# A two-layer decoder trunk: layer 0 in stages of 128, 128 and 256 tokens, and the state weights of both layers prepared together

**Profiler page.** One profiled execution on the slowest core, in us unless ns is written; L12 is line 12 of the kernel. 1 busy time (PEld: TensorE's weight loads), 2 busy tenths in 40 slices (PEclk: granted clock), 3 DMA queues, 4 the chain that ended last, 5 costly groups with the idle time before them and its releaser, 6 DMA issues.

```text
span 3421.2 us, 37138 instructions
## 1 busy us (share of the span) xinstructions
PE 2985.9 (87%) x10968; PEld 1932.0 (56%) x10968; DVE 2683.2 (78%) x6636; ACT 991.4 (29%) x2372; POOL 1037.7 (30%) x1082
## 2 busy tenths in 40 slices
PE   8998989889998989888999789889999777777775
PEld 7787757445776656454776456445776432223222
DVE  6566598889976988888967898888967988855556
ACT  2141234333211343333212243333211233322111
POOL 1000132333323233333223333333223333333332
PEclk9999999999999999889999899999999999999997
DMA  5345799999999999999999999999999999999997
GB/s 181 117 142 178 279 419 409 417 410 404 408 405 418 415 411 414 403 419 399 406 408 419 418 399 418 407 405 399 416 408 416 417 410 421 415 418 398 421 421 300
DMA packets 221510, 1299.15 MB, mean 380 GB/s; under 512 B 23872, under 2 KB 36544, under 8 KB 90112
## 3 DMA queue, kind: packets, MB, share of 16 engines
q0 software_dynamic: 150352, 1083.53, 77.2%
q1 hardware_dynamic: 62640, 209.06, 15.8%
q10 hardware_dynamic: 8320, 4.19, 0.4%
HBM read 1282.01 MB, written 14.68 MB: 379 GB/s over the span
## 4 chain that ended last, share of the span: by engine, by line
PE 46%; DMA 24%; DVE 22%; issue 5%; ACT 3%; POOL 0%; DVEq 0%; ACTq 0%; POOLq 0%
DMA heap<-table_uv,heap 24%; PE ps L974 20%; PE ps L1203 15%; DVE heap L2166 9%; PE ps L1135 4%; PE ps L1028 2%; DVE heap L1862 2%; PE ps L1079 1%; PE ps L1085 1%; ACT heap L1486 1%; DVE temp L2033 1%; PE ps L1097 1%; DVE heap L2177 1%; PE ps L1009 0%; DVE temp L1764 0%
## 5 line engine op out<-in xcount | busy, mean ns | idle before, releaser
L1203 PE MATMUL ps<-heap 128*128 128x512 f32 x2852 | 1437.1, 638 | 372.0 <-ACT heap L1486 351.7
L945 POOL DMA_INDIRECT heap<-table_uv,heap x1024 | 1006.4, 983 | 2011.2 <-PE ps L1203 1556.0
L2166 DVE CUSTOM_DVE_ANT_0 heap<-heap,ps 128x1024 f32<-128x1024 f32 x1016 | 1229.8, 1215 | 289.4 <-DMA heap<-table_uv,heap 284.2
L1203 PEld LDWEIGHTS ps<-heap 128*128 128x128 f32 x2852 | 536.7, 199 | 1049.5 <-ACT heap L1486 580.0
L974 PE MATMUL ps<-hT,ring 128*128 128x256 f32 x3840 | 871.0, 381 | 8.0 <-DVEq L2074 5.0
L974 PEld LDWEIGHTS ps<-hT,ring 128*128 128x128 f32 x3840 | 730.4, 191 | 170.2 <-issue 73.3
L1504 ACT ACTIVATE heap<-heap 128x2 f32<-128x2 f32 x512 | 104.0, 203 | 1314.2 <-DVE heap L2166 1309.3
L1862 DVE SCALAR_TENSOR_TENSOR heap<-heap 128x1024 f32<-128x1024 f32 x304 | 388.8, 1279 | 0.0
L1486 ACT ACTIVATE heap<-ident,heap 128x128 f32<-128x128 f32 x713 | 281.9, 396 | 304.1 <-DVE heap L2177 294.5
L2177 DVE SCALAR_TENSOR_TENSOR heap<-heap 128x2 f32<-128x2 f32 x512 | 110.1, 215 | 171.7 <-ACT heap L1504 162.9
L1135 PE MATMUL ps<-temp,ring 128*128 128x256 f32 x640 | 151.1, 385 | 10.4 <-DVE temp L2058 8.9
(11 more groups left out here) (266 smaller groups left out, 2398.8 us busy)
## 6 DMA issues: line engine op xcount, KB each, us to landing
ring<-weights SPq DMA_DIRECT2D x344, 512.0 KB, 8.7
ring<-ssm_par SPq DMA_DIRECT2D x36, 512.0 KB, 11.2
heap<-table_uv,heap POOLq DMA_INDIRECT x1024, 11.2
ssm_par<-heap POOLq DMA_DIRECT2D x12, 512.0 KB, 4.1
ring<-weights SPq DMA_DIRECT2D x20, 256.0 KB, 7.9
ssm_par<-heap ACTq DMA_DIRECT2D x8, 512.0 KB, 3.7
ssm_par<-heap POOLq DMA_DIRECT2D x8, 256.0 KB, 3.6
xT<-x_cm SPq DMA_DIRECT2D x2, 512.0 KB, 5.0
```

The source lines that it names most:

```text
L945: pool.indirect_dma_start(rows[:, j, :], None, table_uv, bass.IndirectOffsetOnAxis(expert[:, tile % 2, k:k + 1], 0)).then_inc(row_landed[j ...
L1203: mm = pe.matmul(ps[:, SUM_BANK + half, :], diag[:, PE_TURN[v] % DIAGS, :], rows[:, v % NR, D + half * 512:D + (half + 1) * 512], start=(k ...
L2166: dve.tensor_tensor_reduce(row, row, token, 1.0, 0.0, ALU.mult, ALU.add, act_st[:, g % WIDE, pick % GROUP:pick % GROUP + 1]).then_inc(dott ...
```

**Starting point.**

- median of 3 runs: 3428.85 us (3422.04 to 3429.51)
- span of the profiled execution: 3421.2 us
- busy: PE, DVE, ACT, POOL: 2985.9, 2683.2, 991.4, 1037.7 us
- moved by DMA: 1299.15 MB, mean 380 GB/s
- chain that ended last: PE 46%, DMA 24%, DVE 22%, issue 5%, ACT 3%

**Computes.**

```python
for l in range(DEPTH):                                   # DEPTH = 2
    h = rmsnorm(x, norm1_g[l])
    z = h @ w_in[l]
    u_pool, u_ssm, q, k, v, gate_logits = jnp.split(z, offsets, axis=-1)
    y_pool = pool_branch(u_pool, pool_w[l], pool_scale[l]) @ pool_proj[l]
    y_ssm = ssm_branch(u_ssm, ...) @ ssm_proj[l]         # diagonal complex scan over positions
    y_attn = attention_branch(q, k, v, positions) @ attn_proj[l]
    g = jax.nn.sigmoid(gate_logits).reshape(B, L, N_BRANCHES, D)
    merged = g[:, :, 0] * y_pool + g[:, :, 1] * y_ssm + g[:, :, 2] * y_attn
    x = x + merged @ w_out[l]
    h2 = rmsnorm(x, norm2_g[l])
    x = x + peer_ffn(h2, ...)                            # top 16 of 16,384 experts for each of 8 heads
return rmsnorm(x, final_g)

# in peer_ffn, for a chunk of tokens with expert numbers e and gates g:
a = jnp.einsum('cd,ckd->ck', hx, u_tab[e])
out = jnp.einsum('ck,ckd->cd', g * jax.nn.gelu(a), v_tab[e])
```

**Change tried.** Layer 0 is worked in three stages, of 128, 128 and 256 tokens; layer 1 keeps two of 256. A stage of 128 holds one tile. All buffers, matmuls and vector steps take the width of their stage, and the carried state of the scan, the pooling history and the input x are handed over between the three stages of layer 0. Poles, rates and the table of state rotations are computed for both layers in one go (steps twice as wide); input weights and powers stay one pass for each layer. The first stage's order is rearranged, and the planner gets weights by stage width and more conditions on when a step may be placed.

```diff
 N = 256
-STAGES = 2 * DEPTH
+SPANS = ((0, 0, 1), (0, 1, 1), (0, 2, 2), (1, 0, 2), (1, 2, 2))
+STAGES = len(SPANS)
+LAYER = [layer for layer, _, _ in SPANS]
+FROM = [at for _, at, _ in SPANS]
+HELD = [n for _, _, n in SPANS]
+WIDTH = [n * P for n in HELD]
+FIRST = [layer * NT + at for layer, at, _ in SPANS]
+STAGE_OF = [u for u, n in enumerate(HELD) for _ in range(n)]
+LATER = [at > 0 for at in FROM]
...
-    prep = ("pa", "pb", "pd", "ptb", "pca", "ptab")
-    out = [("squares", 0, 0), ("mean", 0, 0), ("pool_u", 0, 0), ("angles", 0), ("pool_u", 0, 1), ("windows", 0)]
-    out += [(kind, 0) for kind in prep]
-    out += [("q", 0, 0), ("q", 0, 1), ("q", 0, 2), ("k", 0, 0), ("k", 0, 1), ("k", 0, 2), ("masks", 0), ("v", 0, 0)]
     weigh = lambda layer: [("tb", layer, m, half) for m in range(4) for half in range(2)] + [("wt", layer, m) for m in range(4)]
-    att = [(T, h) for T in range(2) for h in range(SLOTS)]
-    fill = [[("v", 0, 1), ("v", 0, 2)], [("mix", 0, 0), ("mix", 0, 1)] + pair(0, 0), pair(1, 0), pair(2, 0), pair(3, 0),
-            [("ssm_u", 0, 0), ("ssm_u", 0, 1)], weigh(0)[:8], weigh(0)[8:10] + [("ssm_x", 0, 0), ("ssm_x", 0, 1)]]
+    out = [("squares", 0, 0), ("mean", 0, 0), ("pool_u", 0, 0), ("pool_u", 0, 1), ("angles", 0), ("pa", 0), ("windows", 0), ("pb", 0)]
+    out += [("q", 0, 0), ("q", 0, 1), ("q", 0, 2), ("pd", 0), ("ptb", 0), ("pca", 0), ("ptab", 0)]
+    out += [("k", 0, 0), ("k", 0, 1), ("k", 0, 2), ("masks", 0), ("v", 0, 0)]
+    att = [(0, h) for h in range(SLOTS)]
+    fill = [[("v", 0, 1), ("v", 0, 2), ("mix", 0, 0), ("mix", 0, 1)], pair(0, 0) + pair(1, 0), pair(2, 0) + pair(3, 0),
+            [("ssm_u", 0, 0), ("ssm_u", 0, 1)]]
     out += attention_order(0, att, fill)
-    out += [(kind, 1) for kind in prep]
-    out += pair(0, 2) + [("ssm_y", 0, 0), ("ssm_x", 0, 2), ("ssm_x", 0, 3)] + weigh(0)[10:] + pair(1, 2) + pair(2, 2)
-    out += [("ssm_y", 0, 1)] + pair(3, 2) + [(kind, 0, i) for i in range(2) for kind in ("glu_gate", "glu_val")]
-    for mm in range(4):
-        out += pair(mm, 1)
-    return out + weigh(1)[:10] + [("out", 0, i) for i in range(4)] + [("mean", 0, 1)] + weigh(1)[10:] + query_order(0)
+    out += pair(0, 2) + weigh(0)[:8] + pair(1, 2) + weigh(0)[8:] + [("pd", 1), ("ptb", 1)]
+    out += [("ssm_x", 0, 0), ("ssm_x", 0, 1)] + pair(2, 2) + [("ssm_y", 0, 0), ("ssm_x", 0, 2), ("ssm_x", 0, 3)] + pair(3, 2)
+    out += [("ssm_y", 0, 1), ("pca", 1)] + weigh(1)[:4] + [(kind, 0, i) for i in range(2) for kind in ("glu_gate", "glu_val")]
+    out += pair(0, 1) + pair(1, 1) + weigh(1)[4:8] + pair(2, 1) + pair(3, 1)
+    return out + [("out", 0, i) for i in range(4)] + weigh(1)[8:] + [("mean", 0, 1)] + query_order(0)
...
 def query_order(u):
 
-    out = []
+    out, tiles = [], [FIRST[u] + t for t in range(HELD[u])]
     for h in range(PH):
-        out += [("wq", u, h), ("score", u, h), ("top", 2 * u, h), ("settle", 2 * u, h)]
-    for h in range(PH):
-        out += [("top", 2 * u + 1, h), ("settle", 2 * u + 1, h)]
-    return out + [("htok", u, 1, half) for half in range(2)]
+        out += [("wq", u, h), ("score", u, h), ("top", tiles[0], h), ("settle", tiles[0], h)]
+    for tile in tiles[1:]:
+        for h in range(PH):
+            out += [("top", tile, h), ("settle", tile, h)]
+    return out + [("htok", u, tile, half) for tile in tiles if tile % 2 for half in range(2)]
...
-            def dense(item, b, names, src, rows_n=8, width=N, norm=None):
+            def dense(item, b, names, src, rows_n=8, norm=None):
 
 
                 u = item[1]
+                width = WIDTH[u]
                 for i, name in enumerate(names):
                     for k in range(rows_n):
                         if norm is not None and i == 0:
                             pe.wait_ge(normed, 9 * norm + k + 2)
-                        mm = pe.matmul(ps[:, b, i * width:(i + 1) * width], piece(u, name, k * P, P), src[:, k, :],
+                        mm = pe.matmul(ps[:, b, i * width:(i + 1) * width], piece(u, name, k * P, P), src[:, k, 0:width],
                                        start=(k == 0), stop=(k == rows_n - 1))
...
             def prep_poles(layer):
                 dt, x, decay, theta, kk, theta_c, tmp = (S(i) for i in range(1, 8))
-                a_re, a_im = vec[:, layer, V_ARE:V_ARE + PAIRS], vec[:, layer, V_AIM:V_AIM + PAIRS]
+                a_re, a_im = vec[:, :, V_ARE:V_ARE + PAIRS], vec[:, :, V_AIM:V_AIM + PAIRS]
...
-            def prep_table(layer):
+            def prep_table():
                 w_re, w_im, t0, t1 = S(21), S(22), S(23), S(24)
-                if layer:
-                    for k in (0, 6):
-                        dve.wait_ge(par_stored[k], 32 * layer)
+                f_re, f_im = (w.rearrange("p l g -> p (l g)") for w in (w_re, w_im))
...
                 for e in range(6):
-                    d = 1 << e
-                    t = [wide[:, i, 0:16 * d].rearrange("p (g c) -> p g c", c=d) for i in range(2)]
-                    yield from complex_scale(tab[:, 0, :, d:2 * d], tab[:, 1, :, d:2 * d], tab[:, 0, :, 0:d], tab[:, 1, :, 0:d],
-                                             w_re, w_im, t[0], t[1])
+                    d, per = 1 << e, DEPTH * PAIRS if e < 5 else PAIRS
+                    for g in range(0, DEPTH * PAIRS, per):
+                        t = [wide[:, i, 0:per * d].rearrange("p (g c) -> p g c", c=d) for i in range(2)]
+                        yield from complex_scale(tab[:, 0, g:g + per, d:2 * d], tab[:, 1, g:g + per, d:2 * d], tab[:, 0, g:g + per, 0:d],
+                                                 tab[:, 1, g:g + per, 0:d], f_re[:, g:g + per], f_im[:, g:g + per], t[0], t[1])
```

More of the change, by code:

```diff
@@ L148, in stage_order @@
             [("glu_gate", u, 1), ("glu_val", u, 1)], [("mix", u, 0), ("mix", u, 1)]]
+    each = len(fill) // len(att)
+    fill = [[item for part in fill[each * n:each * (n + 1)] for item in part] for n in range(len(att))]
     return out + attention_order(u, att, fill) + merge_order(u) + query_order(u)
@@ L193, in weight_of @@
+        return n, us * (share if kind not in ("v", "ssm_x", "ssm_y") else 1.0)
+    small = .12 if eng == "DVE" else .2
     if eng == "ACT":
-        return {"squares": (4, .6), "hload": (2, .6), "final": (4 if part == 0 else 1, .6), "mean": (1, .5), "ssm_u": (16, .29), "ssm_y": (16, .29), "q": (4, .6), "k": (4, .6),
+        n, us = {"squares": (4, .6), "hload": (2, .6), "final": (4 if part == 0 else 1, .6), "mean": (1, .5), "ssm_u": (16, .29), "ssm_y": (16, .29), "q": (4, .6), "k": (4, .6),
@@ L204, in final_part, with tokens_of @@
 def final_part(kind):
     return len(CHAIN[kind]) - 1
+def tokens_of(u):
+    return [(("htok", u, FIRST[u] + t, 1), 1) for t in range(HELD[u])]
 def prior(item):
@@ L212, in prior @@
     if kind == "squares":
-        home = [end("home", 2 * u - 4 + i, half) for i in range(2) for half in range(2)] if u >= 2 else []
-        return home + ([end("htok", u - 1, t, 1) for t in range(2)] if u else [])
+        home = [end("home", FIRST[u] - NT + i, half) for i in range(HELD[u]) for half in range(2)] if LAYER[u] else []
+        return home + (tokens_of(u - 1) + [end("wq", u - 1, PH - 1)] if u else [])
     if kind == "home":
@@ L217, in prior @@
     if kind == "final":
-        return [end("htok", STAGES - 1, t, 1) for t in range(2)] + ([end("final", u - 1)] if u else [])
+        return tokens_of(STAGES - 1) + ([end("final", u - 1)] if u else [])
     if kind == "mean":
@@ L221, in prior @@
     if kind == "ssm_x":
-        ready = [end("ssm_u", u, item[2] // 2)] + ([end("inject", u)] if u % 2 else [])
+        ready = [end("ssm_u", u, item[2] // 2)] + ([end("inject", u)] if LATER[u] else [])
         if u == 0:
@@ L230, in prior @@
     if kind == "att_s":
-        i = (2 * item[4] + item[3] // 2) // 2
-        return [end("q", u, i), end("k", u, i)] + ([end("masks", 0)] if u == 0 else [])
+        return [end(kind, u, i) for kind in ("q", "k") for i in range(3)] + ([end("masks", 0)] if u == 0 else [])
     if kind == "att_e":
@@ L246, in prior @@
         return {0: [end("mix", u, i) for i in range(2)], 1: [end("glu_val", u, i) for i in range(2)],
-                2: [end("att_o", u, 2 * (u % 2) + T, h) for T in range(2) for h in range(SLOTS)]}[item[3]]
+                2: [end("att_o", u, FROM[u] + T, h) for T in range(HELD[u]) for h in range(SLOTS)]}[item[3]]
     if kind == "out":
@@ L254, in prior @@
     if kind == "score":
-        if item[2] >= 4:
-            return [end("wq", u, item[2]), end("top", 2 * u, item[2] - 4)]
-        return [end("wq", u, item[2])] + ([end("top", 2 * u - 1, PH - 1)] if u else [])
+        if item[2] >= 4 and FIRST[u] % 2 == 0:
+            return [end("wq", u, item[2]), end("top", FIRST[u], item[2] - 4)]
+        return [end("wq", u, item[2])] + ([end("top", FIRST[u] - 1, PH - 1)] if u > 1 else [])
     if kind == "top":
-        return [end("score", u // 2, item[2])] + ([(("settle", u - 1, PH - 1), 0)] if u else [])
```

(124 more changed lines are left out.)

272 lines of the change are left out of this document (144 added, 128 removed).

**Effect.** Slower: a run takes 5.5% more time than it did.

The changed kernel takes 3614.94 us (3609.56 to 3617.37, 3 runs) against 3428.85 us: 1.0547 times the time of before, with a 95% interval of 1.0528 to 1.0565. That is 186 us slower, where 20 us faster was forecast. The span of the profiled execution is 3613.1 us, against 3421.2.

The account below looks back on a forecast made before the run. Transfers, full at 412 GB/s behind the first gather, were taken as the bound, so that gather's start and the bytes after it set the end: 3429 - 150 + 130 = 3409 us; predicted 3408 us, range 3370 to 3455.

Parts of the forecast that it names:

- TensorE's added work fits: Behind the first gather: the moved half stage adds about 170 us to TensorE's 2617, which still fits in the longer stretch.
- The sum: Whole kernel: 3429 us before, less 150 for the earlier first gather, plus 130 for re-read weights, gives 3409 us.
- The first term: Ahead of the first gather: half the token work goes, so gathers start at 235 us, 150 us earlier (200 to 265).
- The second term: Behind the first gather: a fifth stage reads weights again, about 52.7 MB, costing 128 us at 412 GB/s or 136.
- The way to slower that was named: First stage: state preparation and the weight ring hold it, first gather at 285 us, 3460 us in all; slower had 0.25.

**Why the prediction was wrong.**

**The main cause.** The kernel became 186 us slower because the 256-token stage of layer 0 has only one tile's picks to pass behind. In the kernel before, such a stage runs for 684 us beside the picks, nearly two tiles of 385 to 395 us, and it has two. A stage begins only when the picks of the stage before it have begun. Cut in 128, 128 and 256, the first two stages hold one tile each: the stage of 256 starts at 782 us, beside the second tile's picks, which end at 1144 us. For the next 212 us the gathers stop, and TensorE works off the 887 matmuls that are left, with the transfers at 0.37 of their time. With half the dense matmuls left out of that stage the wait was 116 us, and the kernel took 3522.86 us in place of 3614.94. With layer 0 cut in 256, 128 and 128 the wait moved to the first tile of layer 1, which is where a stage of 256 then follows a stage of one tile, and was 203 us. Whether another order of the work beside the second tile would shorten the wait was not tested; TensorE was busy there for 351 of 396 us, so by these numbers it had room for some 45 us of it (an estimate).

**The step that failed: that TensorE's added work fits.** The prediction set 170 us of moved work against the 3003 us behind the first gather, of which TensorE was busy for 2617, and found room. The room was there on average and not at the place. In the kernel before, TensorE is already busy for 715 of the 781 us of the first two tiles, and its slack lies with the last tiles, where no stage runs beside the picks (476 of 638 us from 2750 us on). The half stage was moved into the fullest stretch, and the picks of the third tile cannot be chosen before the products of the whole 256-token stage are done. The sum had no term for this wait; it is 212 us. The moved work was larger too: TensorE's busy time behind the first gather grew by 225 us, not 170.

**The first term, the start of the gathers: right in kind, too large by 35 us.** The prediction put the first gather at 235 us, 150 us earlier; it came at 269.6 us, 115 earlier. Matmuls of 128 columns came every 113 ns, as counted, but TensorE was busy for 230 us and not for 185. Not all of the stage's matmuls became cheaper: the 192 that prepare the state weights do not depend on the number of tokens (22.5 us before, 23.7 after), and the 160 of the state-space branch that use these weights, narrowed from 64 to 32 columns, took 38.8 us in place of 26.0. And for a part of the stage the clock stood at its lower level: 0.89 on average, against 0.98 before. How the 45 us divide between the two was not isolated. VectorE's 178 us were near the 170 that were forecast.

**The second term, the weights read a fifth time: the bytes were right, their price was not the same in both kernels.** The direct queue moved 52.7 MB more, as worked out. In the kernel before, where the transfers are full, reading 46 MB of weights once more cost 106 us, the full price. In the changed kernel, leaving out 45 MB of these reads gave back only 44 us, since the work beside the first tile then holds the picks (439 us for that tile, against 385.5 before, with the transfers at 0.87). With those reads left out, GpSimd waited there 32 us longer than before for TensorE's weighted sums, and 18 us at the end for the second tile's picks to be chosen; and with layer 0 cut in 256, 128 and 128 the two tiles that had a 128-token stage beside them took 457 and 459 us. So such a tile is slow wherever it stands; which engine's work sets its length was not isolated.

**The sum by stretches.** The start of the gathers gained 115 us; the first tile took 93 us more, about 40 of them for the re-read weights; the wait took 212; the rest of the kernel was unchanged to 0.1 us. That is 190 of the 192 us by which the two traced spans differ. Without the wait, 115 us won against 93 lost would leave a gain of 22 us by these stretches; no run had the cut without the wait.

**The way to slower that was named.** The prediction named a first stage that stays long, with the first gather at 285 us, for 3460 us. The first gather did come late, at 269.6 us and above the 200 to 265 that were given, but that was 35 us; the loss came from the third stage.

**The preparation.** Preparing the state weights of both layers together, with no split, measured 1.0015 times the time before: it took 21 us of work from VectorE ahead of the first gather, and the first gather came no earlier (389.8 us against 384.5).

**What to carry to other kernels.**

Where the work of a later stage is hidden behind the picks of an earlier one, check for every stage how much time it has to hide in, not the sum over the span: here a stage that had been spread over 684 us kept 362 us of cover when two tiles became one, and 212 us came out at the end. Uneven stages move this to the place where a large stage follows a small one. A smaller first piece starts the bound stream earlier, but it also shortens the cover of what comes next, and each added stage reads its weights again.

**What the runs showed of the hardware.**

TensorE's clock fell within the short first stage of the changed kernel. By stretches of 10 us:

```profile
130.00:140.00 10.00, 10.00 (x93) 9.80 (x90) 7.89 (x25) 4.33 (x12) 5.30 (x10) 1.00 0.97 324
140.00:150.00 10.00, 6.05 (x49) 5.88 (x49) 8.21 (x35) 1.67 (x2) 0.60 (x2) 0.89 1.02 357
150.00:160.00 10.00, 10.00 (x49) 10.00 (x49) 0.00 (x0) 0.75 (x3) 3.30 (x6) 0.50 0.73 268
160.00:170.00 10.00, 10.00 (x48) 10.00 (x48) 9.04 (x20) 3.67 (x14) 2.50 (x5) 0.50 0.38 131
```

At a granted clock of 1.00 TensorE does 93 matmuls in 10 us, at 0.50 it does 48 or 49 (all of them short, of 32 or 128 columns), and its busy time reads 10.00 in both. In the 10 us in which the clock fell TensorE was busy for 6.05; it then stayed at 0.50 through two rows in which the busy time reads 10.00. The two levels are 2.4 and 1.2 GHz. The Trainium skill, "TensorE: Matmul & The Clock Gate", section "Part 1: The HAM clock gate", says that the lower of these levels is the default and that activity releases it; the trace agrees as to the lower level, with 0.50 right after the pause; the release did not come at once, as the two rows at 10.00 busy and 0.50 show, and there the measurement decides. A busy row of TensorE must be read with the clock beside it.

The transfers held 412 GB/s over 3003 us of the kernel before. The Trainium skill, "DMA: Bandwidth & Descriptors", section "Specifications", gives 435 GB/s as the ceiling of the fabric and about 358 GB/s as the share of HBM for one core; on this one core the measured rate stays under the first and is above the second, and the measurement decides.
